# Expert selection of a two-block network: candidate sums on GpSimd, two heads interleaved, and a shorter lead of up tiles

**Trace summary.** One profiled execution on the slowest core, in us unless ns is written; L12 is line 12 of the kernel. 1 busy time (PEld: TensorE's weight loads), 2 busy tenths in 40 slices (PEclk: granted clock), 3 DMA queues, 4 the chain that ended last, 5 costly groups with the idle time before them and its releaser, 6 DMA issues. The chain is left out here.

```text
span 3093.4 us, 53809 instructions
## 1 busy us (share of the span) xinstructions
PE 2988.8 (97%) x20906; PEld 2608.6 (84%) x20906; DVE 1920.4 (62%) x3659; ACT 1347.9 (44%) x2053; POOL 132.4 (4%) x62
## 2 busy tenths in 40 slices
PE   8998999999999999999999999999998999999898
PEld 7697889899898869888989989887777979777797
DVE  4489864787647648986478764755534564543546
ACT  4442444444444544244444444445424444442444
POOL 0061000000000006100000000000000000000000
PEclk9999999999999999999999999999999999999999
DMA  5243354544555424335454455553234545223444
GB/s 214 93 180 123 123 191 177 193 154 155 190 183 197 164 97 171 128 135 191 178 192 147 163 190 194 186 191 123 96 136 150 189 178 214 73 96 136 156 185 150
DMA packets 68022, 493.59 MB, mean 160 GB/s; under 512 B 7576, under 2 KB 7584, under 8 KB 8352
## 3 DMA queue, kind: packets, MB, share of 16 engines
q1 hardware_dynamic: 67568, 490.42, 43.6%
q0 software_dynamic: 304, 1.06, 0.1%
HBM read 490.39 MB, written 1.06 MB: 159 GB/s over the span
## 5 line engine op out<-in xcount | busy, mean ns | idle before, releaser
L780 DVE TENSOR_TENSOR ring_l<-ring,tile_h 128x1024 fp32r<-128x1024 f32 x648 | 765.0, 1222 | 667.9 <-ACT tile_h L735 663.8
L735 ACT ACTIVATE tile_h<-ring 128x1024 fp32r<-128x1024 f32 x644 | 645.7, 1051 | 533.2 <-PE ps L666 445.3
L634 PE MATMUL ps<-x_h,tile_h 128*128 128x256 f32 x2016 | 575.5, 285 | 2.1 <-issue 2.1
L635 PE MATMUL ps<-x_l,tile_h 128*128 128x256 f32 x2016 | 570.0, 283 | 0.0
L636 PE MATMUL ps<-x_h,ring_l 128*128 128x256 f32 x2016 | 569.9, 283 | 0.0
L634 PEld LDWEIGHTS ps<-x_h,tile_h 128*128 128x128 f32 x2016 | 386.4, 192 | 3.1 <-issue 2.8
L635 PEld LDWEIGHTS ps<-x_l,tile_h 128*128 128x128 f32 x2016 | 386.5, 192 | 0.2
L636 PEld LDWEIGHTS ps<-x_h,ring_l 128*128 128x128 f32 x2016 | 386.3, 192 | 0.0
L739 ACT ACTIVATE arena<-ps 128x512 f32 (+1 forms) x160 | 95.6, 597 | 432.2 <-PE ps L636 346.5
L664 PE MATMUL ps<-tile_h,w_even 128*128 128x512 f32 x640 | 249.5, 390 | 3.6 <-DVE w_even L805 3.6
L664 PE MATMUL ps<-tile_h,w_odd 128*128 128x512 f32 x640 | 249.3, 390 | 0.6 <-DVE w_odd L805 0.6
(11 more groups left out here) (322 smaller groups left out, 5598.8 us busy)
## 6 DMA issues: line engine op xcount, KB each, us to landing
ring<-stream SPq DMA_DIRECT2D x464, 1024.0 KB, 4.8
cs<-consts SPq DMA_DIRECT2D x1, 1712.5 KB, 8.6
x<-x_in SPq DMA_DIRECT2D x1, 1024.0 KB, 5.1
arena<-scratch POOLq DMA_DIRECT2D x1, 1024.0 KB, 7.8
out<-x SPq DMA_DIRECT2D x2, 512.0 KB, 2.7
tab<-table SPq DMA_DIRECT2D x1, 1.0 KB, 8.4
scratch<-arena POOLq DMA_DIRECT2D x1, 12.0 KB, 5.0
```

Source lines behind the costliest of these rows:

```text
L634: nc.tensor.matmul(out, uh[:, c, f], x_h[:, c, :], start=(c == 0), stop=False)
L635: nc.tensor.matmul(out, uh[:, c, f], x_l[:, c, :], start=False, stop=False)
L735: nc.scalar.activation(tile_h[:, j % 2, n], slot(k + j)[:, n], ACT.Copy).then_inc(hi_ready, 1)
L780: nc.vector.tensor_tensor(low_of(k + j)[:, n], slot(k + j)[:, n], tile_h[:, j % 2, n].bitcast(F32), ALU.subtract).then_inc(lo_ready, 1)
```

**Starting point.**

| what | us |
|---|---|
| median of 3 runs (lowest to highest) | 3100.95 (3099.68 to 3102.25) |
| span of the profiled execution | 3093.4 |
| TensorE busy (matmul) | 2988.8 (97%) |
| VectorE / ScalarE / GpSimd busy | 1920.4 / 1347.9 / 132.4 |
| first layer: key rows start on VectorE (L1309) | 170.7 |
| first layer: the products that complete `chosen` start (L1387, one for each token half) | 270.7 and 283.5 |
| first layer: a Gelu of an up tile on ScalarE (L739), a table load (L1191), an exponential (L1191) | 0.598, 1.283, 0.310 |
| first layer: first one-hot operation starts (L1395) | 287.1 |

**Computes.**

```python
def peer_ffn(h, w_query, sub_keys, expert_u, expert_v):
    ...
    q = (xt @ w_query).reshape(T, PEER_HEADS, 2, HALF_Q).astype(jnp.float32)
    scores = jnp.einsum('thpc,hpnc->thpn', q, sub_keys.astype(jnp.float32))
    top_s, top_i = lax.top_k(scores, PEER_TOPK)
    cand_s = top_s[:, :, 0, :, None] + top_s[:, :, 1, None, :]
    ...
    best_s, best_pos = lax.top_k(cand_s, PEER_TOPK)
    idx = jnp.take_along_axis(cand_i, best_pos, axis=-1)
    gate = jax.nn.softmax(best_s, axis=-1)
    ...
        u = expert_u[ic]
        act = jax.nn.gelu(jnp.einsum('cd,ced->ce', xc, u).astype(jnp.float32), approximate=False)
        v = expert_v[ic]
        return jnp.einsum('ce,ced->cd', (gc * act).astype(v.dtype), v)
```

**Patch.** The candidate sums move from VectorE to GpSimd, with two buffers for sums; on VectorE the four key steps of head h alternate with the four selection steps of head h-2. Six instead of ten up tiles run ahead of the gate rows, three instead of seven of them in split form. The transposes of the second token half come after the sixth up tile, those of the first before it, and one-hot rows of the first half are made before the second half's copies are read. The gate groups are spread over ten instead of six up tiles.

```diff
-EARLY = 10
+EARLY = 6
...
-DVE_A, DVE_B = 132, 117
+DVE_A, DVE_B = 116, 117
...
-        SPLIT_UPS = 7
+        SPLIT_UPS = 3
...
         def pool_early_lows(pool, l):
-            for n in range(AHEAD):
+            def low(n):
...
+            def sums(h):
+                pool.wait_ge(top_ready, l * 8 + (h + 1))
+                one, two, c = top[:, :, 2 * h, :], top[:, :, 2 * h + 1, :], cand[:, h % 2, :, :]
+                nc.gpsimd.tensor_tensor(c[:, :, 0:16 * WIDE].rearrange("p t (a b) -> p t a b", a=WIDE),
+                                        one[:, :, 0:WIDE].unsqueeze(3).to_broadcast([P, TT, WIDE, 16]),
+                                        two.unsqueeze(2).to_broadcast([P, TT, WIDE, 16]), ALU.add)
+                nc.gpsimd.tensor_tensor(c[:, :, 16 * WIDE:PAIRED].rearrange("p t (a b) -> p t a b", b=NARROW),
...
+                                        ALU.add).then_inc(cand_ready, 1)
+
+            low(0)
+            for h in range(8):
+                low(h + 1)
+                sums(h)
+            for n in range(9, AHEAD):
+                low(n)
...
         def groups_ahead(at):
-            return min(GROUPS, (4 * at + 10) // 11)
+            return min(GROUPS, (8 * at + 20) // 39)
...
+            def turn_chosen(tt):
                 pe.wait_ge(chosen_ready, l * TT + (tt + 1))
                 for c in range(3):
                     last = nc.tensor.transpose(ps[tt][:, c * P:(c + 1) * P], chosen[:, tt, c, :], ident)
                 last.then_inc(sel_mm, 1)
+
+            for j in range(EARLY - 1):
+                early_up(j)
+            pe.wait_ge(key_ev, l * 8 + 8)
+            turn_chosen(0)
             early_up(EARLY - 1)
+            turn_chosen(1)
...
                 act_apply(act, 1, l, A_EXP, j // 4, j % 4, ACT.Gelu)
-                if j == 5:
+                if j == 4:
                     for tt in range(TT):
                         act.wait_ge(g_diff, l * TT + (tt + 1))
                         nc.scalar.activation(gexp[:, tt, :, :], gexp[:, tt, :, :], ACT.Exp).then_inc(g_exp, 1)
...
+            chosen_out(0)
             act_apply(act, 1, l, A_EXP, (EARLY - 1) // 4, (EARLY - 1) % 4, ACT.Gelu)
+            chosen_out(1)
...
+            def key_steps(h):
+                rows = [(tt, 2 * h + s) for tt in range(TT) for s in range(2)]
                 dve.wait_ge(key_ev, l * 8 + (h + 1))
...
                 carry_wait()
                 for n, (tt, r) in enumerate(rows):
                     last = nc.vector.max(top[:, tt, r, 8:16], sc2[:, n, :])
-                step.after(last)
+                last.then_inc(top_ready, 1)
+                yield
+                dve.wait_ge(top_ready, l * 8 + (h + 1))
...
-                one, two = top[:, :, 2 * h, :], top[:, :, 2 * h + 1, :]
-                for tt in range(TT):
-                    nc.vector.scalar_tensor_tensor(cand[:, tt, 0:16 * WIDE].rearrange("p (a b) -> p a b", a=WIDE),
-                                                   one[:, tt, 0:WIDE].unsqueeze(2).to_broadcast([P, WIDE, 16]), 0.0,
-                                                   two[:, tt, :].unsqueeze(1).to_broadcast([P, WIDE, 16]), ALU.add, ALU.add)
...
+            def sum_steps(h):
+                c, c2 = cand[:, h % 2, :, :], cand2[:, h % 2, :, :]
+                dve.wait_ge(cand_ready, l * 8 + (h + 1))
                 carry_wait()
                 for tt in range(TT):
-                    last = nc.vector.max(best[:, tt, h, 0:8], cand[:, tt, :])
-                step.after(last)
+                    last = nc.vector.max(best[:, tt, h, 0:8], c[:, tt, :])
+                done = step.mark(last)
+                yield
+                step.until(done)
...
+            for h in range(2):
+                side_by_side(key_steps(h))
+            for h in range(2, 8):
+                side_by_side(key_steps(h), sum_steps(h - 2))
+            side_by_side(sum_steps(6), sum_steps(7))
...
-            carry_wait()
-            base = l * (2 * GROUPS)
-            with dve.Fori(0, GROUPS // 2) as i:
-                for b in range(2):
-                    one_hot(0, base, 2 * i, 16 * i + 8 * b, b)
+                carry_wait()
+                with dve.Fori(tt * GROUPS // 4, (tt + 1) * GROUPS // 4) as i:
+                    for b in range(2):
+                        one_hot(0, base, 2 * i, 16 * i + 8 * b, b)
```

More of the change, by code:

```diff
@@ L119, in after, with mark, until @@
     def after(self, ins):
+        self.until(self.mark(ins))
+    def mark(self, ins):
         self.n += 1
         ins.then_inc(self.sem, 1)
-        self.eng.wait_ge(self.sem, self.layer * self.per_layer + (self.start + self.n))
+        return self.n
+    def until(self, n):
+        self.eng.wait_ge(self.sem, self.layer * self.per_layer + (self.start + n))
     def close(self):
         assert self.n == self.per_layer, f"{self.n} steps"
-DVE_A, DVE_B = 132, 117
+DVE_A, DVE_B = 116, 117
 def program(nc, stream, x_in, consts, table, scratch, out):
@@ L543, in program @@
         topb = room(TT * P).bitcast(BF16).rearrange("p (t h n) -> p t h n", t=TT, h=16)
-        cand = room(TT * PAIRED).rearrange("p (t n) -> p t n", t=TT)
-        cand2 = room(TT * PAIRED).rearrange("p (t n) -> p t n", t=TT)
+        cand = room(2 * TT * PAIRED).rearrange("p (b t n) -> p b t n", b=2, t=TT)
+        cand2 = room(2 * TT * PAIRED).rearrange("p (b t n) -> p b t n", b=2, t=TT)
         best = room(TT * P).rearrange("p (t h n) -> p t h n", t=TT, h=8)
@@ L574, in program @@
         eh_ready, el_ready = sem("eh_ready"), sem("el_ready")
+        top_ready, cand_ready = sem("top_ready"), sem("cand_ready")
         FIRST_WQ = 2
-        SPLIT_UPS = 7
+        SPLIT_UPS = 3
         AHEAD = 8 - FIRST_WQ + SPLIT_UPS
@@ L849, in pool_early_lows @@
                                             ALU.subtract).then_inc(el_ready, 1)
+            def sums(h):
[5 more added lines that the diff above has]
+                nc.gpsimd.tensor_tensor(c[:, :, 16 * WIDE:PAIRED].rearrange("p t (a b) -> p t a b", b=NARROW),
+                                        one[:, :, WIDE:16].unsqueeze(3).to_broadcast([P, TT, 16 - WIDE, NARROW]),
+                                        two[:, :, 0:NARROW].unsqueeze(2).to_broadcast([P, TT, 16 - WIDE, NARROW]),
+                                        ALU.add).then_inc(cand_ready, 1)
[5 more added lines that the diff above has]
+                low(n)
         GROUPS = SEQ // 8
@@ L1033, in pe_block1 @@
             pe.wait_ge(wq_ev, l * 8 + 8)
-            for j in range(EARLY - 1):
-                early_up(j)
-            pe.wait_ge(key_ev, l * 8 + 8)
-            for tt in range(TT):
+            def turn_chosen(tt):
                 pe.wait_ge(chosen_ready, l * TT + (tt + 1))
@@ L1191, in act_block1, with chosen_out @@
                         nc.scalar.activation(gexp[:, tt, :, :], gexp[:, tt, :, :], ACT.Exp).then_inc(g_exp, 1)
-            for tt in range(TT):
+            def chosen_out(tt):
                 act.wait_ge(sel_mm, l * TT + (tt + 1))
@@ L1301, in dve_block1 @@
             dve_split_x(dve, 2 * l + 1)
-            for h in range(8):
+            def key_steps(h):
+                rows = [(tt, 2 * h + s) for tt in range(TT) for s in range(2)]
                 dve.wait_ge(key_ev, l * 8 + (h + 1))
-                rows = [(tt, 2 * h + s) for tt in range(TT) for s in range(2)]
                 carry_wait()
@@ L1318, in dve_block1 @@
                     last = nc.vector.max(top[:, tt, r, 8:16], sc2[:, n, :])
-                step.after(last)
+                last.then_inc(top_ready, 1)
+                yield
+                dve.wait_ge(top_ready, l * 8 + (h + 1))
                 carry_wait()
                 for n, (tt, r) in enumerate(rows):
-                    nc.vector.max_index(topi[:, tt, r, 8:16], top[:, tt, r, 8:16], sc2[:, n, :])
-                one, two = top[:, :, 2 * h, :], top[:, :, 2 * h + 1, :]
-                for tt in range(TT):
-                    nc.vector.scalar_tensor_tensor(cand[:, tt, 0:16 * WIDE].rearrange("p (a b) -> p a b", a=WIDE),
-                                                   one[:, tt, 0:WIDE].unsqueeze(2).to_broadcast([P, WIDE, 16]), 0.0,
-                                                   two[:, tt, :].unsqueeze(1).to_broadcast([P, WIDE, 16]), ALU.add, ALU.add)
[L1329 to L1332, removed]
@@ L1333, in dve_block1 @@
-                step.after(last)
+                    last = nc.vector.max_index(topi[:, tt, r, 8:16], top[:, tt, r, 8:16], sc2[:, n, :])
+                yield
+            def sum_steps(h):
+                c, c2 = cand[:, h % 2, :, :], cand2[:, h % 2, :, :]
+                dve.wait_ge(cand_ready, l * 8 + (h + 1))
                 carry_wait()
                 for tt in range(TT):
-                    last = nc.vector.max(best[:, tt, h, 0:8], cand[:, tt, :])
-                step.after(last)
+                    last = nc.vector.max(best[:, tt, h, 0:8], c[:, tt, :])
+                done = step.mark(last)
+                yield
```

(24 more changed lines are left out.)

**After the run.** New time over old: 1.0065, so slower.

The changed kernel takes 3119.88 us (median of 4, 3111.35 to 3124.24) against 3101.41 us before (4 runs, 3099.68 to 3102.25): ratio 1.0065, 95% interval 1.0049 to 1.008. That is 18.5 us slower; 9 were forecast.

What follows compares the result with a forecast made beforehand. TensorE was taken to bound the stage. New costs of 17.5 us a layer against the removed waits and slow restart gave +3 and +9 us, taken as +9 in all: 3110 us, between 3098 and 3120.

Steps and rivals of the forecast that it cites:

- full-form tiles: Four up tiles a layer turn from split to full form, 7.07 instead of about 5.8 us: 5 us more work.
- what was booked as removed: TensorE's waits and slow restart: 12.9 and about 2 us off the first layer, 7.4 and perhaps 1 off the second.
- slow restart: TensorE's slow restart, credited as removed: about 2 us in the first layer, perhaps 1 in the second.
- if a short wait hides part: Allowance on the layer sums of +3 and +9 us: they may be less, so +9 us in all was taken.
- The new costs: Per layer, first-transpose wait 3.5, second-half wait 5, first one-hot group 2, down tiles 2, full-form tiles 5: 17.5 us.
- The built-in waits: TensorE idle at the transposes: about 3.5 us for the late exponential, about 5 us between the two token halves.
- first one-hot group: Not hidden behind an up tile any more, it adds an estimated 2 us a layer.
- the exponential behind the fifth Gelu: ScalarE's exponential follows the fifth up tile's Gelu; with table load and VectorE's last three operations, about 3.5 us TensorE idle.
- The 20 us of the selection: Candidate sums, 12.1 plus 14.3 us a layer, leave VectorE, so the selection should end about 20 us sooner.

**Why the prediction had the side right and the size wrong.**

**The main cause.** The change lets TensorE ask for the first half of the selected values after five up tiles instead of nine, and pays for it with waits and a lower clock. In the first layer TensorE comes to the transposes at 247.4 instead of 270.4 us, 23 us sooner, while VectorE has the values 20.4 us sooner. With the new selection put in alone, under the old lead of ten tiles and with seven of them split as before, the kernel takes 3087.1 us, 16 us less than before. With only three of the ten tiles split it takes 3095.0. With six tiles ahead instead of ten, and the gate groups and the exponential moved with them, it is the changed kernel at 3119.9 us. Each set against the kernel before as measured beside it, these are -16.3, -6.7 and +18.5 us. So the medians give -16.3 for the new selection (which holds the new order of the transposes, with one more tile in front of the second half's), +9.5 for the full-form tiles and +25.2 for the shorter lead.

**What the 25 us are.** In each layer of the changed kernel TensorE waits 7.0 us at the two transposes, 1.6 or 1.9 at the first gate group and 2.2 at the first down tile; with ten tiles ahead and three split it waits 0.9 us in all. That is 10 us a layer. Nearly another 4 us are work at the lower clock: in the first layer the transposes behind the first wait take 0.87 instead of 0.55 us, the tile between the transposes 8.44 instead of 7.07, the first gate group 1.46 instead of 0.86, ten matmul records 3.93 instead of 2.40. The granted clock over 245 to 265 and 265 to 285 us is 0.90 and 0.84, where it stays at 1.00 with ten tiles ahead. Together this makes some 14 us; the stage from the last key score to the first down tile is 14.2 and 14.4 us longer in the two layers.

The Trainium skill, "TensorE: Matmul & The Clock Gate", section "HAM oscillation — how this bites in real kernels", says that waits that keep coming back make the array lose its full clock again and again. This case agrees: two stretches at the lower clock in each layer, one for each group of waits, with a mean granted clock of 0.57 over 250.5 to 254.5 us and 0.54 over 264.0 to 271.5 us in the first.

**The step that failed: what was booked as removed.** The sum took off 12.9 us of waits and 2 of slow restart in the first layer, 7.4 and 1 in the second, 23.3 in all. Put in alone, the new selection took off 16.3 us by the medians (12 to 23 by the 95% interval, so its end is close to the booked sum), or 12.5 and 6.7 us of the two stages. The first layer's share was read from one trace, and that trace had a long wait. The same stage, unchanged, in another run (with two tiles repeated in the second layer only) waits 8.0 us instead of 12.2 and takes 138.9 us instead of 144.5, and the second layer waits 7.4. The candidate sums on VectorE run long where they meet GpSimd's work (up to 2.45 us each, and 0.2 where GpSimd is idle), and they took 26.4 us in the one trace and 23.2 in the other; that is 3.2 of the 4.2 us between the two waits. Two traces don't say how often the stage is long. With 144.5 and 138.6 us as the stages of before the change costs 4.4 and 10.5 us, 14.9 in all; with 138.9 it is 10.0 and 10.5, 20.5 in all; the measured 18.5 us lie between.

Of the 9.5 us between the 9 forecast and the 18.5 measured, 7.0 are this term by the medians. Another 2.7 are a deduction: a worked sum of 11.7 us was lowered to 9 "if a short wait hides part", for which no row stood. The waits and the lower clock account for all that the shorter lead adds to the stages, so nothing was hidden.

**The new costs were right in their sum, by luck.** They were put at 17.5 us a layer, 35 in all, and measured 34.8 by the medians, from the new selection alone (16.3 us below before) to the changed kernel (18.5 above). The parts differ. The built-in waits were forecast, for a layer, at 3.5 us at the first transposes (the terms named for it add up to about 3.0), 5 at the second, 2 for the first one-hot group and 2 more at the down tiles, 12.5 in all. In the first layer they measured 3.38, 3.63, 1.63 and 1.7 more, 10.3. The second is shorter only because the tile in front of it took 8.44 us. The reason given for the first, the exponential behind the fifth Gelu, was half of it: VectorE's own chain reaches that point in the same tenth of a microsecond. The full-form tiles were put at 5 us a layer, 10 in all; alone under the old lead they cost 9.5 us by the medians and 5.5 by the stages, and which is nearer stays open. Against these, the lower clock behind the new waits, nearly 4 us a layer, was put at nothing, though 3 us of slow restart were credited as removed with the old ones.

**The 20 us of the selection were right, but not for the reason given.** The forecast let the selection end some 20 us sooner because the candidate sums, 26.4 us, leave VectorE. In the changed kernel the first half of the selected values is complete 34.6 us after the last key score instead of 54.7. With the sums on GpSimd but seven tiles still split it takes 46.9 us, in both layers, against 54.7 and 49.0 before: a gain of 7.8 and 2.1 us only. GpSimd's work then lasts longer and holds up other operations of VectorE's, six of which take 13.5 us instead of 1.2. The other 12 us of the gain come from splitting three tiles instead of seven, which ends GpSimd's work before those operations. The prediction had counted the fewer split tiles only as more work for TensorE.

**What was not the change.** The two profiled executions differ by 23.7 us, of which 9.6 come after the changed stages, most of it from a stretch at the lower clock at the start of the second block. With two repeated tiles put into the kernel before, and no other edit, the same stretch shows (0.58 granted over 20 us, against 0.59 in the changed kernel and 1.00 in the profile of before). Runs of the unchanged kernel spread from 3092.1 to 3108.1 us, the shortest at the highest mean clock; that this stretch is what comes and goes in them is likely, but only one of them was traced.

**What to carry to other kernels.**

When work that another engine waits for gets faster, move the point where its result is wanted by less than the gain, and compare the two in the same unit: here 20 us were gained and four tiles, some 23 us, were given away. Take the gain from a run of that part alone: work taken off an engine was in part time spent beside another engine, and it came back at the next operations (7.8 and 2.1 us gained where 26.4 us of work had gone). A wait of a few microseconds costs more than its length, since the work behind it can run at half clock; put the price of the work behind it into the sum. And where a wait differs between two equal layers of the same trace (12.2 and 7.4 us), take the spread as a warning before crediting the longer one.

**What was not expected of the hardware.**

VectorE's casts, subtractions and integer shifts stretch to as much as 2.3 to 2.5 us beside a GpSimd operation of 2.4 us, whatever their own 0.2 to 0.3 us, while its maximum, index search and replace keep their 0.26 to 0.29 us. With all six early tiles of the changed kernel split instead of three, four such operations take 9.1 instead of 1.1 us and the selected values come 8 us later; the kernel takes 3141.1 instead of 3119.9 us though its tiles are the cheaper ones. The Trainium skill, "GPSIMD Engine Reference", section "1. Specifications", says that GpSimd shares its interface to the on-chip memory with VectorE, and that instructions with two inputs there or in a two-port mode contend. The trace agrees for the subtractions, which have two inputs (0.28 us alone, 2.49 beside GpSimd); that the casts and shifts run in such a mode no run here shows.
